# A two-layer streaming trunk on one core: interleaved first loads, routing inside the last out-projection block, and expert weights loaded two steps at a time

### What does this kernel compute?

```python
def hierarchical_moe(xn, w_group, b_group, w_expert, b_expert, w_up, w_down):
    ...
    g_idx = jnp.argmax(group_logits, axis=-1)
    ...
    top_logits, top_idx = lax.top_k(in_group, TOP_K)
    ...
    for e in range(N_EXPERTS):
        h = t @ w_up[e]
        h = jax.nn.silu(h[:, :EXPERT_FF]) * h[:, EXPERT_FF:]
        y = y + gates[:, e:e + 1] * (h @ w_down[e]).astype(f32)

def reference(x, ...):
    h = x
    for layer in range(DEPTH):
        hn = rms_norm(h, norm_mix_g[layer])
        h = h + (hybrid_lru_mlstm_mixer if layer % 2 == 0 else diff_attention)(hn, ...)
        h = h + hierarchical_moe(rms_norm(h, norm_ffn_g[layer]), ...)
    return rms_norm(h, final_norm_g)
```

### What does the change do?

At the start the transposed input and the first weight slot are loaded in turns, in halves and quarters, and the first projection runs in two parts over them; 9 warm-up products stand where 20 were. In the last out-projection block of each layer, tile 0 is turned and its part of the router is run with fewer products left behind the block. Three of four residual sums stand ahead of the ranks, the first half of the gather ahead of the totals, the gate arithmetic behind the first half's copy, and both normalized rows are written by ScalarE. Expert weights lie in HBM with two steps side by side, 32 KB in a row; in the middle batches of a layer one transfer of 4 MB fills two neighbouring slots, and elsewhere one step is read as 16 KB out of each 32 KB.

```diff
-WARM = 20
+WARM = 9
...
+def doubled(step):
+
+    layer, n = divmod(step, LAYER_STEPS)
+    first = NB - DEFER[layer]
+    n -= MIX_STEPS
+    if n < 2 * MOE_STEPS or n >= NB * MOE_STEPS - 2 * MOE_STEPS * layer:
+        return False
+    if n < first * MOE_STEPS:
+        return n % 2 == 0
+    n -= first * MOE_STEPS
+    return n < DEFER[layer] * KT and n % 2 == 0
...
 def places_of_steps():
...
+        ages = [-1 if u is None else u for u in user]
+        a = min(range(SLOTS), key=lambda s: ages[s])
+        double = doubled(step)
+        if double:
+            oldest = sorted(range(SLOTS), key=lambda s: ages[s])[:3]
+            pairs = [s for s in oldest if s + 1 in oldest]
+            double = bool(pairs)
+            if double:
+                a = min(pairs, key=lambda s: ages[s] + ages[s + 1])
+        turns[a] += 1
+        steps = (step, step + 1) if double else (step,)
+        last = max([user[a + m] for m in range(len(steps)) if user[a + m] is not None], default=None)
+        for m, s in enumerate(steps):
+            place[s], before[s] = (a + m, a, turns[a] - 1), last
+            user[a + m] = s
...
             for n in range(2):
                 sp.dma_start(raw[:, n * GH:(n + 1) * GH, :], x_turned[n]).then_inc(turned_loaded[n], 16)
+                quarter = slice(n * SLOT // 4, (n + 1) * SLOT // 4)
+                sp.dma_start(slot(0)[:, quarter], mixer_slots[0, 0][:, quarter]).then_inc(quarter_loaded[n], 16)
...
+                    if step in DOUBLES:
+                        at = PLACE[step][0]
+                        sp.dma_start(ring[:, at:at + 2, :], moe_slots[layer, b, n // 2]).then_inc(loaded(step), 16)
+                    else:
+                        sp.dma_start(slot(step), moe_slots[layer, b, n // 2, :, n % 2, :]).then_inc(loaded(step), 16)
...
             def mix_end(layer, finish):
 
+                rows = (TT * NH + TT * NQ) * layer
                 finish(2)
-                stream_turned(layer, (0, 1))
-                finish(3)
+                pe.wait_ge(h_ready, rows + 2)
+                stream_turned(layer, 0, range(TT), (0, 1))
+                stream_turned(layer, 1, range(TT), (2, 3))
+                finish(3, range(KT // 2, KT - 2))
+                pe.wait_ge(h_ready, rows + 3)
+                stream_turned(layer, 2, (0,), (4, 5, 6, 7))
+                finish(3, range(KT - 2, KT))
                 wait_free(pe, f"router{layer}")
                 if layer == 0:
                     pe.wait_ge(params_loaded, 16 * N_PARAMS)
-                router(layer, (0, 1))
-                stream_turned(layer, (2, 3))
-                full(router(layer, (2, 3)), f"router{layer}")
+                router(layer, 0, range(TT), (0, 1))
+                router(layer, 1, range(TT), (2, 3))
+                router(layer, 2, (0,), (4, 5, 6, 7))
+                pe.wait_ge(h_ready, rows + 4)
+                stream_turned(layer, 3, (1,), (4, 5))
+                stream_turned(layer, 4, (1,), (6, 7))
+                router(layer, 3, (1,), (4, 5))
+                full(router(layer, 4, (1,), (6, 7)), f"router{layer}")
...
-                begin_sums(range(0, TT * NH // 2))
+                begin_sums(range(0, 3))
...
-                begin_sums(range(TT * NH // 2, TT * NH)).then_inc(acc_set, 1)
+                begin_sums(range(3, TT * NH)).then_inc(acc_set, 1)
+
+                for n in gather_banks:
+                    wait_read(pe, last_fill(layer, n))
+                g = layer * NB
+                pe.wait_ge(xs_ready, TT * (layer + 1))
+                pe.wait_ge(sel_ready, g + 1)
+                gather(g, 0, 0)
                 name = f"total{layer}"
...
                 gather(g, 0, 1, range(GH // 2))
...
                 take_gathered(layer, g, 0, 0)
+                gate(layer)
                 take_gathered(layer, g, 0, 1)
...
-        "moe_slots": np.concatenate(moe, axis=2),
+        "moe_slots": np.concatenate(moe, axis=2).reshape(LAYERS, NB, MOE_STEPS // 2, 2, P, SLOT)
+                       .transpose(0, 1, 2, 4, 3, 5),
```

More of the change, by code:

```diff
@@ L112, in load_order @@
                 yield down_step(layer, b, q)
-def places_of_steps():
-    user, turns, place, before = [None] * SLOTS, [0] * SLOTS, {}, {}
-    for step in load_order():
+def doubled(step):
[8 more added lines that the diff above has]
+    return n < DEFER[layer] * KT and n % 2 == 0
+def places_of_steps():
+    user, turns, place, before, doubles = [None] * SLOTS, [0] * SLOTS, {}, {}, []
+    order = list(load_order())
+    n = 0
+    while n < len(order):
+        step = order[n]
+        n += 1
         if is_extra(step):
             continue
[L121 to L128, removed]
+        ages = [-1 if u is None else u for u in user]
[13 more added lines that the diff above has]
+            user[a + m] = s
+        if double:
+            doubles.append(step)
+            n += 1
+    return place, before, doubles
+PLACE, USER, DOUBLES = places_of_steps()
 def late_order(layer):
@@ L217 @@
                                         "mmax2", "sc2", "o0", "mmax3", "sc3", "o1"]
-    + [f"mix0.{i}" for i in range(4)] + ["norm1.0", "norm1.1", "router0", "norm1.2", "norm1.3", "rank0", "total0"]
-    + list(attend_fills()) + ["dy2", "dy3", "end mix1.2", "norm3.0", "norm3.1", "end mix1.3", "router1", "norm3.2",
-                              "norm3.3", "rank1", "total1"]
+    + [f"mix0.{i}" for i in range(4)] + ["norm1.0", "norm1.1", "norm1.2", "router0", "norm1.3", "end mix0.3", "norm1.4",
+                                         "rank0", "total0"]
+    + list(attend_fills()) + ["dy2", "dy3", "end mix1.2", "norm3.0", "norm3.1", "norm3.2", "router1", "norm3.3",
+                              "end mix1.3", "norm3.4", "rank1", "total1"]
 )
-HELD = ("mix1.2", "mix1.3", "dk2", "dk3", "dv2", "dv3")
+HELD = ("mix0.3", "mix1.2", "mix1.3", "dk2", "dk3", "dv2", "dv3")
 def assign():
@@ L228, in assign @@
     for name in FILLS:
+        if name == "pass":
+            rested.append(rested.pop(0))
+            continue
         if name.startswith("end "):
@@ L390, in build @@
         cols_loaded = sem("cols_loaded")
-        half_loaded = sem("half_loaded")
+        quarter_loaded = [sem(f"quarter_loaded{n}") for n in range(2)]
         sums_ready = sem("sums_ready")
@@ L501, in build, with last_fill @@
         BLOCKS = 4
+        hy_banks, gather_banks = (0, 1), (2, 3)
+        def last_fill(layer, bank):
+            before = FILLS[:FILLS.index(f"total{layer}") + 1]
+            return [n for n in before if BANK.get(n) == bank][-1]
         def bank_of(name):
@@ L544, in loaded @@
                 return extra_loaded[EXTRAS.index(step % LAYER_STEPS)]
-            return slot_loaded[PLACE[step][0]]
+            return slot_loaded[PLACE[step][1]]
         def wait_slot(eng, step):
@@ L551, in wait_slot @@
             else:
-                eng.wait_ge(loaded(step), 16 * (PLACE[step][1] + 1))
+                eng.wait_ge(loaded(step), 16 * (PLACE[step][2] + 1))
         def h_of(t, q):
@@ L617, in load @@
                 layer, n = divmod(step, LAYER_STEPS)
+                if step - 1 in DOUBLES:
+                    return
                 if n == EXTRAS[2]:
@@ L628, in load @@
                 if step == 0:
-                    sp.dma_start(slot(0)[:, 0:SLOT // 2], mixer_slots[0, 0][:, 0:SLOT // 2]).then_inc(half_loaded, 16)
                     for t in range(TT):
@@ L636, in load @@
                     b, n = SOURCE[step]
-                    sp.dma_start(slot(step), moe_slots[layer, b, n]).then_inc(loaded(step), 16)
-            def dense_expert(layer, b, j):
[L640 to L644, removed]
+                    if step in DOUBLES:
[3 more added lines that the diff above has]
+                        sp.dma_start(slot(step), moe_slots[layer, b, n // 2, :, n % 2, :]).then_inc(loaded(step), 16)
+            def dense_expert(layer, b, j):
+                for a in range(2):
+                    w = moe_slots[layer, bass.ds(b, 1), :, :, a, j * D:(j + 1) * D].rearrange("b k p n -> p (b k) n")
+                    up = ring[:, 0:2, :].rearrange("p r (k a n) -> p a (r k) n", k=2, a=2)
+                    down = ring[:, 2, :].rearrange("p (q a n) -> p a q n", q=2, a=2)
+                    sp.dma_start(up[:, a, :, :], w[:, 0:4, :]).then_inc(dense_load[layer], 16)
+                    sp.dma_start(down[:, a, :, :], w[:, 4:6, :]).then_inc(dense_load[layer], 16)
             def dense(layer):
@@ L772, in project_raw @@
                 w = slot(0).rearrange("p (i k n) -> p i k n", i=2, k=KT)
-                if i == 0:
-                    pe.wait_ge(half_loaded, 16)
-                else:
+                if i == 1:
                     wait_slot(pe, 0)
                 wait_free(pe, name)
[L778 to L783, removed]
@@ L784, in project_raw @@
-                full(ins, name)
[L786 to L795, removed]
-                name = f"router{layer}"
[L798 to L806, removed]
```

(76 more changed lines are left out.)

### Where does the old version spend its time?

One profiled execution on the slowest core, in us unless ns is written; L12 is line 12 of the kernel. 1 busy time (PEld: TensorE's weight loads), 2 busy tenths in 40 slices (PEclk: granted clock), 3 DMA queues, 4 the chain that ended last, 5 costly groups with the idle time before them and its releaser, 6 DMA issues.

```text
span 1146.5 us, 13954 instructions
## 1 busy us (share of the span) xinstructions
PE 869.9 (76%) x6214; PEld 451.3 (39%) x6214; DVE 219.6 (19%) x490; ACT 125.9 (11%) x325; POOL 23.5 (2%) x38
## 2 busy tenths in 40 slices
PE   9999996966666656478999999888665576575654
PEld 8867553422121212245666646443222222232312
DVE  3844221111011000011216634110001010101002
ACT  1312110000000001001102422000000000000002
POOL 1000000100000000000003000000000000000000
PEclk9999998988797888889999999898889979889888
DMA  9964689999999999999999338999999999999995
GB/s 357 427 270 147 245 345 428 421 429 428 428 428 428 426 428 428 428 427 428 426 426 402 153 118 325 421 427 427 426 429 428 427 428 426 428 429 428 426 426 236
DMA packets 33887, 441.63 MB, mean 385 GB/s; under 512 B 5920, under 2 KB 6048, under 8 KB 7072
## 3 DMA queue, kind: packets, MB, share of 16 engines
q1 hardware_dynamic: 32624, 440.13, 91.4%
q10 hardware_dynamic: 1200, 0.56, 0.2%
HBM read 439.63 MB, written 1.05 MB: 384 GB/s over the span
## 4 chain that ended last, share of the span: by engine, by line
issue 40%; PE 34%; DMA 23%; DVE 2%; ACT 0%; POOL 0%; POOLq 0%
DMA ring<-in_moe_slots 23%; PE bank L1005 5%; PE bank L830 5%; PE bank L929 4%; PE bank L976 3%; PE bank L1057 3%; PE bank L990 2%; PE bank L962 1%; PE bank L1245 1%; PE bank L1185 1%; PE bank L1190 1%; PE bank L782 1%; PE bank L841 1%; PE bank L1051 1%; PE bank L848 1%
## 5 line engine op out<-in xcount | busy, mean ns | idle before, releaser
L1005 PE MATMUL bank<-ring,arena 128*32 128x512 f32 x2016 | 295.9, 724 | 162.6 <-DMA ring<-in_moe_slots 150.7
L1005 PEld LDWEIGHTS bank<-ring,arena 128*32 128x32 f32 x2016 | 63.0, 122 | 355.2 <-DMA ring<-in_moe_slots 204.9
L976 PE MATMUL bank<-ring,arena 128*32 128x256 f32 x1280 | 81.4, 400 | 25.0 <-DMA ring<-in_moe_slots 20.9
L1922 DVE TENSOR_TENSOR arena<-bank,cols 128x512 f32<-128x512 f32 x32 | 22.1, 692 | 332.2 <-PE bank L962 332.2
L962 PEld LDWEIGHTS bank<-arena,xs 128*128 128x128 f32 x512 | 62.2, 199 | 31.6 <-issue 31.2
L990 PE MATMUL bank<-arena 128*128 128x256 f32 x256 | 71.1, 406 | 0.0
L962 PE MATMUL bank<-arena,xs 128*128 128x128 f32 x512 | 67.8, 288 | 1.8 <-DVE arena L1935 1.2
L976 PE MATMUL bank<-ring,hx 128*32 128x256 f32 x640 | 45.9, 437 | 29.5 <-DMA ring<-in_moe_slots 28.2
L1421 ACT ACTIVATE arena<-bank 128x512 f32<-128x512 f32 x16 | 9.6, 597 | 510.9 <-PE bank L1005 510.9
L976 PEld LDWEIGHTS bank<-ring,arena 128*32 128x32 f32 x1280 | 39.7, 114 | 64.1 <-DMA ring<-in_moe_slots 26.8
L830 PE MATMUL bank<-hx,ring 128*128 128x256 f32 x256 | 56.6, 380 | 0.0
(11 more groups left out here) (263 smaller groups left out, 626.5 us busy)
## 6 DMA issues: line engine op xcount, KB each, us to landing
ring<-in_moe_slots SPq DMA_DIRECT2D x186, 2048.0 KB, 40.4
ring<-in_mixer_slots SPq DMA_DIRECT2D x15, 2048.0 KB, 22.0
arena<-in_moe_slots SPq DMA_DIRECT2D x4, 2048.0 KB, 9.9
hx<-in_moe_slots SPq DMA_DIRECT2D x2, 2048.0 KB, 7.7
ring<-in_mixer_slots SPq DMA_DIRECT2D x2, 1024.0 KB, 8.9
xs<-in_x_turned SPq DMA_DIRECT2D x2, 512.0 KB, 4.5
hx<-in_x SPq DMA_DIRECT2D x2, 512.0 KB, 8.4
out<-xs SPq DMA_DIRECT2D x2, 512.0 KB, 3.1
```

The costliest lines, as they stand in the source:

```text
L976: ins = pe.matmul(y[e * CAP:(e + 1) * CAP, 0:QUARTER], turned[:, f, e * CAP:(e + 1) * CAP], w[:, e, f, :], start=(f == 0), stop=(f == FT - ...
L1005: ins = pe.matmul(hy[half][e * CAP:(e + 1) * CAP, :], xg[buf][:, n, e * CAP:(e + 1) * CAP], slot_e(step)[:, e, half * HALF:(half + 1) * HALF],
L1922: dve.tensor_tensor(xg[buf][:, part * GH:(part + 1) * GH, :], gather_ps[part][:, :].rearrange("p (k c) -> p k c", k=GH), cols[:, at:at + G ...
```

### How fast was the old version?

| what | value |
|---|---|
| time, median of 3 runs (1147.03 to 1147.55) | 1147.15 us |
| profiled execution: its own time, and its span | 1148.22 us, 1146.5 us |
| TensorE busy | 869.9 us (76%) |
| VectorE / ScalarE busy | 219.6 us / 125.9 us |
| bytes moved | 441.63 MB, mean 385 GB/s |
| TensorE's chain of waits: DMA into the ring | 23% of the span |
| 2 MB loads of expert weights into the ring | 186, median 40.4 us from issue to landing |

### What happened to the run time?

New time over old: 0.9951, so close to no change.

The changed kernel takes 1142.09 us, the median of six runs (1141.24 to 1144.0); the kernel before, run beside it, takes 1147.59. The ratio is 0.9951, with a 95% interval of 0.9941 to 0.9961: 5.6 us faster, by the ratio. The profiled execution has a span of 1140.4 us against 1146.5.

A forecast was written before the change was run, and what follows sets the result against it. The prediction took the kernel to be bound for most of its span by the expert weight stream. Routing 4.4, start 1.5 and rows 2 us summed to 8 us, giving 1139.5 us, with 1133.5 to 1144.5 as the range.

The forecast's parts named there:

- Rows of 32 KB: Expert weight stream: fewer, longer rows over some 46 pairs save a small overhead each, by estimate 0.5%, 2 us.
- The way to a slower kernel: Weight stream: a pair waits for two slots; queues empty 0.3 us at each of 46 pairs give 1155 us; slower, chance 0.07.
- Routing: Ahead of each layer's first expert step: a shorter chain of turnings, sums and gather saves 2.2 us per layer, 4.4 in all.
- The first half: Routing, last out-projection block: four of eight late turnings and a quarter of the router's products stay behind it, about 1.1 us.
- The second half: Routing, sums and gather: one sum of four stays behind the ranks, about 1 us; half the gather goes ahead of the totals.
- Start: Kernel start: with quarters and 9 warm-ups the spread of the root, before at 16.81 us, should come 1.5 us earlier.

### Why the time lay in the range although its terms were off

The main cause of the measured 5.6 us is the length of the rows in the weight stream. Loading two steps as one transfer of 4 MB in rows of 32 KB (a pair), alone on the kernel before, gave 1144.13 us against 1147.89 (ratio 0.9966), and taking it alone out of the changed kernel left 2.6 us of gain (0.9977). The forecast of 1139.5 us, with a range to 1144.5, held the 1142.09 us, but its largest term was the routing with 4.4 us, and the rows stood in it with 2. That the time lay in the range is in part luck: routing and start together brought 3.2 us less than forecast, and the rows 1.0 us more.

**Rows of 32 KB: the mechanism was right, the size was too small.** The forecast said that longer rows save a small overhead each and took 0.5% of the stream's time for it, an estimate with no row behind it, over 46 pairs; there are 44. The windows from 200 to 400 us show 427 GB/s with rows of 16 KB and 431 with rows of 32 KB, which is 0.9%. By the packets of the changed kernel in that window, a row of 16 KB takes 615.7 ns in the mean and one of 32 KB 1218.3 ns, so 13.1 ns are saved where two become one. The 44 pairs carry 184.5 MB; at 427 and at 431 GB/s that is 432 and 428 us, 4.0 us apart, and the lead along the stream (how much earlier than in the kernel before the same bytes had moved) grew by 1.6 us over the pairs of each layer. That it is the row and not the transfer was shown by the same 4 MB transfers in rows of 16 KB: they ran at 428 GB/s, and the lead did not grow. The time of that kernel is a weaker witness: it took 1147.5 us where 1145.5 were expected, and in its trace the loss stands ahead of the first pair, where TensorE's granted clock had fallen (0.66 in the mean from 140 to 150 us). The Trainium skill, "DMA: Bandwidth & Descriptors", section "Measured (HBM→SBUF, 128 partitions, SWDGE, issued from GpSimd)", has 341 GB/s at 1 MB and 425 at 16 MB for transfers issued from GpSimd; if loads queued from SyncE gained with their size in that way, 4 MB would have run faster than 2 MB whatever the rows. Here, with several loads queued from SyncE, both sizes give 427 to 428 in rows of 16 KB, and the measurement decides. The Trainium skill, "DMA: Bandwidth & Descriptors", section "Where 436 GB/s comes from", puts the ceiling at 435.2 GB/s; the trace's 431 lies 1% below it, so by estimate from that figure at most 1% more could come.

**The way to a slower kernel did not happen.** A pair waits for two slots, and the forecast's worst case was that the queues run empty. The DMA share stayed at 1.00 from 200 to 400 us, and the median time from issue to landing of the 4 MB transfers was 33.6 us, where 4 MB at 431 GB/s take 9.7, so other loads were still queued ahead of a pair when it was issued.

**Routing: 4.4 us forecast, 2.2 us measured.** The forecast gave each layer about 1.1 us for fewer turnings behind the last out-projection block and 1.1 us for the gather ahead of the totals and most of the sums. The first half was wrong. With the old turning order put back in a kernel without pairs, the time was 1144.68 us against 1144.77. The step that failed was to count products behind the block without asking what they wait behind: in TensorE's program the router products of tile 0 now stand ahead of the turnings of tile 1. In the changed kernel they take 2.76 us where the first part of the router took 1.87, and the four turnings inside the block push it back by 0.4 us. The root of the mean square, taken from the start of the last out-projection blocks, also came 2.1 us later (18.98 against 16.84), because VectorE now copies turned columns ahead of the mean. From the start of these blocks to the choice of experts it took 19.87 us in the changed kernel and 19.85 before: no gain. The second half was right. The gather started 3.25 us earlier, 1.6 of it beyond the 1.64 us by which the out-projection blocks already led, and the first expert step 2.8 us earlier, 1.2 beyond them.

**In layer 0 nothing of that 1.2 us reached the next load.** The first expert step ended at about 152.4 us, but the load behind it was issued at 153.65, only 1.63 us earlier than before. SyncE reads an overflow flag ahead of that load, and the change had moved the flag with the gate arithmetic behind the gather's first copy; it was written at 152.15 us, against 152.33 before, although everything around it had moved up. The waits of SyncE from 100 to 160 us show it; the kernel before (who waited for whom, us in total, times, longest us):

```profile
SPq L648 <- DVE flag L1902: 2.3, 1, 2.3
```

and the changed kernel:

```profile
SPq L698 <- DVE flag L1985: 4.6, 1, 4.6
```

With the flag written about 2 us earlier the load was issued at 152.66 us and the stream led by 2.95 instead of 1.96 us there, but 24 MB later the difference was 0.1 us, and the time of the whole kernel did not change measurably (ratio 0.9954 against 0.9951).

**In layer 1 the profiled execution lost most of its gain to TensorE's clock.** The lead grew by 0.2 us over that routing, and by 1.1 us in the kernel without pairs, whose code there is the same. In the timeline of the changed kernel the same twelve products that begin the sums take 2.84 us in layer 0 and 4.52 in layer 1, and the gather starts 4.99 us behind their start in layer 0 (142.21 to 147.20) and 5.76 us in layer 1 (700.22 to 705.98), 0.8 us more:

```profile
142.21 2.84 PE L1156 MATMUL bank<-hx,ident 128*128 128x256 f32 x12
...
700.22 4.52 PE L1156 MATMUL bank<-hx,ident 128*128 128x256 f32 x12
...
705.98 2.02 PE L1025 MATMUL bank<-arena,xs 128*128 128x128 f32 x16
```

The windows of TensorE there show the granted clock at half, 1.2 of 2.4 GHz, in the stretch from 701 to 703 us:

```profile
697.00:699.00 2.00, 2.00 (x18) 1.00 0.67 156
699.00:701.00 2.00, 1.70 (x11) 0.83 0.96 410
701.00:703.00 2.00, 2.00 (x6) 0.50 1.09 467
703.00:705.00 2.00, 2.00 (x12) 0.82 0.04 16
705.00:707.00 2.00, 2.00 (x14) 1.00 0.00 0
```

In the two stretches ahead of it the engine was idle for 0.30 us of 4. The Trainium skill, "TensorE: Matmul & The Clock Gate", section "What's actually happening", says that K, the clock gate's setting, is binary, with the effective clock at 1.2 or 2.4 GHz; the 0.50 and 1.00 here agree. In the eight profiles of this study the clock fell during a routing in three: the changed kernel, the one with the flag early, and the one with 4 MB in rows of 16 KB. All three have the new turning order, which four of the eight have; in the four with the old order it fell in none. Whether the order brings it on, and how often the clock falls in the timed runs, is open.

**Start: 1.5 us forecast, 0.5 us timed.** The first product that spreads the norm's root over the partitions moved from 16.81 to 15.10 us, about as forecast. Alone on the kernel before, the start took it to 15.59 us and gave 1147.34 us against 1147.87 (0.9996, interval 0.9988 to 1.0005); the lead in the stream was 1.2 us when the experts began and 0.8 to 0.9 us later. The step that failed was to carry a lead of the first 17 us to the end undiminished; where the rest of it goes is not shown.

Step by step the gain is 0.5 us for the start, 2.2 for the routing (the kernel without pairs less the start alone) and 3.0 for the pairs (the changed kernel less the one without pairs). That these add up to the whole follows from how they are taken. The independent sum is the 2.6 us without pairs and the 3.9 us of the pairs alone, 6.5 against the measured 5.6, within the intervals (2.4 to 5.3 us for the pairs alone).

### What carries over to other kernels?

In a kernel that streams weights for most of its span, look at the rate before the serial stages: here 0.9% of the rate during the pairs was worth 3.0 us, more than the 2.2 us from two layers of routing. Try longer rows for each partition, here 32 KB in place of 16, and check by the rate in a window, not by the total alone. When work is moved earlier in an engine's program, ask for each piece what now stands ahead of it, and ask for every value that another queue reads, even a flag for a rare case, whether it moved back. A gain of a stage should be followed to the next transfer's issue: here 2.8 us at layer 0's first expert step (153.30 to 150.49) were 1.6 us at the load behind it (155.28 to 153.65).

### What did the runs show of the hardware that was not expected?

- A row of 32 KB takes 13.1 ns less than two of 16 KB (1218.3 against 2 x 615.7 ns), and with the DMA share at 1.00 that is 431 against 427 GB/s; the size of the transfer, 2 or 4 MB, made no difference (427 to 428).
- TensorE's granted clock can fall to half in the middle of busy work: 0.50 from 701 to 703 us, with TensorE busy for all of the 2 us from 697 to 699 and 1.70 of the 2 us behind them; twelve products took 4.52 us instead of 2.84.
- In layer 0, 1.4 us lay between the end of the flag's write (152.15 + 0.14) and SyncE's issue of the load behind the test of it (153.65), though the step whose slot that load fills had ended at 152.4.
